# Layer 0 expert rows stored once by token and gathered by row number, instead of scattered into an array sorted by expert

### Which function is being tuned?

```python
def grouped_moe(h, router_w, router_b, w_gate, w_up, w_down):
    scores = jax.nn.sigmoid(jnp.einsum('nd,de->ne', h, router_w))
    ...
    # two experts of the best group of four, gates normalised
    gates = jnp.sum(jax.nn.one_hot(expert_idx, N_EXPERTS) * w[..., None], axis=1)
    out = jnp.zeros_like(h)
    for e in range(N_EXPERTS):
        a = jax.nn.silu(h @ w_gate[e]) * (h @ w_up[e])      # 1024 x 512 each
        out = out + gates[:, e:e + 1] * (a @ w_down[e])     # 512 x 1024
    return out
```

### What does the change do?

`h_by_expert` and its 17 zero stores are gone. In its place `h_by_token` (512 rows of 1024) is stored by four plain stores of 512 KB, each as soon as a tile of 128 tokens of h2 is ready. A new product on TensorE (`tokens_by_slot`: for each slot of a tile, one-hot of the slot within the tile, times one-hot of the tile weighted with the token's row number) gives a table of row numbers, 128 x 68; DVE adds the quarter 0 to 3 to each of four groups of 32 partitions. Each tile that is not picked on the chip is then gathered by one indirect load of 128 rows of 1 KB, whose row numbers GpSimd copies into a column of their own first. Only two tiles instead of four are picked on the chip. The zero stores of `y_by_expert` start earlier, from another buffer. The gate weights of the fourth expert are issued ahead of its up weights, behind the stores of h2 and the two picks. The numbers of slots for the last gather are clamped, so that rows held on the chip are not read from places that were never written.

```diff
@@ -34,7 +34,8 @@
 C_ID, C_COS, C_SIN, C_MASK, C_FOLD, C_COUNT = 0, 128, 256, 384, 640, 656
 C_PLACE = 788
 C_RANK = 789
-N_CONST = 805
+C_TOKEN = 805
+N_CONST = 809
 
 R_BEFORE, R_ONES, R_PREFIX = 0, 128, 256
 
@@ -53,6 +54,7 @@
         np.eye(P), cos2[0], cos2[1], sin2[0], sin2[1],
         np.where(j > i, MASKED, 0.0), np.where(i > j, MASKED, 0.0),
         (i % 32 == np.arange(16)), np.tile(np.arange(P + 4), (P, 1)), i % SLOTS + 1, np.tile(rank_constants(16), (P, 1)),
+        4 * (np.arange(4)[None, :] * P + i),
     ], axis=1).astype(np.float32)
     return consts
 
@@ -147,6 +149,7 @@
     FIRST = 4
     SUMMED = (4, 5)
     LATE = 5
+    PICKED = 2
     NZ = NTILE * SLOTS // P
     NLAST = 3
     YZ = (2 * NE - NLAST) * SLOTS // P
@@ -166,7 +169,7 @@
 
 
         mod_d = nc.dram_tensor("mod_rows", [DEPTH, 2, MODW], F32).ap()
-        hsort = nc.dram_tensor("h_by_expert", [NTILE * SLOTS, D], F32).ap()
+        hrows = nc.dram_tensor("h_by_token", [NALL * P, D], F32).ap()
         ysort = nc.dram_tensor("y_by_expert", [(NTILE + NLAST) * SLOTS, D], F32).ap()
 
 
@@ -375,13 +378,14 @@
         ae = qkbuf[0:2 * SLOTS, 7 * Q:8 * Q]
         ysb = [qkbuf[:, (8 + i) * Q:(9 + i) * Q] for i in range(2)] + [qkbuf[:, 640:640 + Q]]
         aTe = qkbuf[:, 2 * Q:2 * Q + P]
-        picked = qkbuf[:, 0:2 * Q].rearrange("p (t s) -> p t s", t=NALL)
-        zeros = qkbuf[:, 2560:3584]
+        picked = qkbuf[:, 0:Q].rearrange("p (t s) -> p t s", t=NALL)
+        slot_hot = qkbuf[:, 2560:2816].rearrange("p (k t s) -> p k t s", k=2, t=NALL)
+        tile_hot = qkbuf[:, 2816:2816 + 2 * NALL * NTILE].rearrange("p (k t n) -> p k t n", k=2, t=NALL)
 
         place_diag = qkbuf[:, 0:512]
         gate_diag = qkbuf[:, 1024:1536]
         hits = qkbuf[:, 1024:1536].rearrange("p (k t) -> p k t", k=2)
-        slots_equal = qkbuf[:, 1024:1792].rearrange("p (k t s) -> p k t s", k=2, t=NALL)
+        slots_equal = [qkbuf[:, 1024 + 256 * i:1280 + 256 * i].rearrange("p (k t s) -> p k t s", k=2, t=NALL) for i in range(PICKED)]
         onehot = qkbuf[:, 640:704].rearrange("p (t s) -> p t s", t=NX)
         equal = qkbuf[:, 704:832].rearrange("p (k t s) -> p k t s", k=2, t=NX)
         ones = qkbuf[:, 832:960]
@@ -396,6 +400,13 @@
         late_pos = mrow[:, 456:456 + 2 * NALL].rearrange("p (k t) -> p k t", k=2)
         late_moved = mrow[:, 464:464 + 2 * NX].rearrange("p (k t) -> p k t", k=2)
         late_rows = mrow[:, 472:472 + 2 * NX].bitcast(I32).rearrange("p (k t) -> p k t", k=2)
+        rows_at = mrow[:, 96:96 + NTILE].bitcast(I32)
+        row_at = [mrow[:, 480 + i:481 + i].bitcast(I32) for i in range(2)]
+        tile_of = mrow[:, 164:164 + 2 * NALL].rearrange("p (k t) -> p k t", k=2)
+        within = mrow[:, 172:172 + 2 * NALL].rearrange("p (k t) -> p k t", k=2)
+        token_row = mrow[:, 180:180 + NALL]
+        late_kept = mrow[:, 484:484 + 2 * NX].rearrange("p (k t) -> p k t", k=2)
+        late_place = mrow[:, 488:488 + 2 * NX].rearrange("p (k t) -> p k t", k=2)
         g2q = ybuf[:, 0:Q]
         place = mt[:, 30:31]
 
...
@@ -522,7 +534,7 @@
             return (l * len(range(r, NE, RING)) + use) * 16
 
         s_pick = Stage(sem('s_first_rows_chosen'), 2)
-        s_first = Stage(sem('s_first_rows_picked'), 4)
+        s_first = Stage(sem('s_first_rows_picked'), PICKED)
         s_hrow = [sem(f's_hrow_{i}') for i in range(2)]
         s_hT = lsem('s_hT')
         s_gu = lsem('s_gateup')
@@ -883,12 +895,12 @@
                         for i in parts:
                             sp.dma_start(*at[i]).then_inc(s_we[l % RING][i], 16)
 
+                    sp.wait_ge(s_hd, 16 * NT[l])
+                    sp.wait_ge(s_first.sem, s_first.at(l, s_first.total))
+                    load_fourth(GATE)
                     first = sp.value_load(tab[l][0:1, 1:2], min_val=0, max_val=NTILE)
                     sp.wait_ge(s_gu[l], first)
                     load_fourth(UP)
-                    sp.wait_ge(s_scat.sem, s_scat.at(l, 32 * NT[l]))
-                    sp.wait_ge(s_first.sem, s_first.at(l, s_first.total))
-                    load_fourth(GATE)
                     sp.wait_ge(s_d[l], first)
                     load_fourth(DOWN)
                     for j in range(1, RING):
@@ -963,21 +975,19 @@
                 if l == 0:
                     store_mod(2)
                     store_mod(4)
-                    pool.wait_ge(s_on.sem, s_on.at(0, NALL))
-                    nc.gpsimd.memset(zeros, 0.0).then_inc(s_zeros, 1)
-                    pool.wait_ge(s_zeros, 1)
-
-                    for n in range(NZ):
-                        pool.dma_start(hsort[n * P:(n + 1) * P, :], zeros).then_inc(s_hz, 16)
+                    pool.wait_ge(s_modw, 32 * n_stored(LATE))
+                    pl.link(nc.gpsimd.memset(mrow[:, :], 0.0))
                     for n in range(YZ, NZ):
-                        pool.dma_start(ysort[n * P:(n + 1) * P, :], zeros).then_inc(s_yz, 16)
+                        pool.dma_start(ysort[n * P:(n + 1) * P, :].rearrange("p (h n) -> p h n", h=2),
+                                       mrow[:, :].unsqueeze(1).broadcast_to([P, 2, MH])).then_inc(s_yz, 16)
                 for t in range(NT[l]):
                     pool.wait_ge(s_ss2.sem, s_ss2.at(l, t + 1))
                     inv_root(st[:, 3, t:t + 1], st[:, 2, t:t + 1], D).then_inc(s_r2.sem, 1)
-                if l == 0:
-                    store_mod(LATE)
-                    pool.wait_ge(s_hz, 16 * NZ)
-                    pool.wait_ge(s_yz, 16 * (NZ - YZ))
+                    if l == 0 and t == 2:
+                        store_mod(LATE)
+                    if l == 0 and t >= 1:
+                        pool.wait_ge(s_h2.sem, s_h2.at(l, t))
+                        pool.dma_start(hrows[(t - 1) * P:t * P, :], h2[:, t - 1, :]).then_inc(s_hd, 16)
 
                 if l + 1 == DEPTH:
                     nc.gpsimd.memset(ones, 1.0)
@@ -986,23 +996,33 @@
                     nc.gpsimd.memset(ysb[0], 0.0).then_inc(s_y[l], 1)
                     continue
 
-                pool.wait_ge(s_slot.sem, s_slot.at(l, 1))
-                for t in range(NT[l]):
-                    pool.wait_ge(s_h2.sem, s_h2.at(l, t + 1))
-                    for k in range(2):
-                        pool.indirect_dma_start(
-                            out=hsort, out_offset=bass.IndirectOffsetOnAxis(ap=posi[:, k, t:t + 1].bitcast(U32), axis=0),
-                            in_=h2[:, t, :], in_offset=None).then_inc(s_scat.sem, 16)
-                pool.wait_ge(s_scat.sem, s_scat.at(l, 32 * NT[l]))
-                pool.wait_ge(s_first.sem, s_first.at(l, s_first.total))
+                pool.wait_ge(s_h2.sem, s_h2.at(l, NT[l]))
+                pool.dma_start(hrows[(NT[l] - 1) * P:NT[l] * P, :], h2[:, NT[l] - 1, :]).then_inc(s_hd, 16)
+
+                def gather_rows(i):
+
+                    pool.indirect_dma_start(
+                        out=hrow[i], out_offset=None, in_=hrows.rearrange("t (q n) -> (t q) n", q=AHEAD),
+                        in_offset=bass.IndirectOffsetOnAxis(ap=row_at[i].bitcast(U32), axis=0)).then_inc(s_hrow[i], 16)
+
+                pool.wait_ge(s_inv, 3)
+                for i in range(2):
+                    nc.gpsimd.tensor_copy(row_at[i], rows_at[:, PICKED + i:PICKED + i + 1]).then_inc(s_col, 1)
+                pool.wait_ge(s_hd, 16 * NT[l])
+                for i in range(2):
+                    pool.wait_ge(s_col, i + 1)
+                    gather_rows(i)
                 pool.wait_ge(s_tot.sem, s_tot.at(l, 1))
                 pairs = pool.value_load(tab[l][0:1, NE + 1:NE + 2], min_val=NE - 2, max_val=NTILE // 2 - 4)
                 with pool.Fori(0, pairs) as n:
                     for i in range(2):
+                        pool.wait_ge(s_hrow[i], n * 16 + 16)
+                        pool.sem_inc(s_passed, 1)
+                        nc.gpsimd.tensor_copy(row_at[i], rows_at[:, bass.ds(n * 2 + (AHEAD + i), 1)]).then_inc(s_col, 1)
                         pool.wait_ge(s_hT[l], n * 2 + (3 + i))
-                        for q in range(AHEAD):
-                            pool.dma_start(hrow[i][q * SLOTS:(q + 1) * SLOTS, :],
-                                           hsort[bass.ds((n * 2 + (AHEAD + i)) * SLOTS, SLOTS), q * Q:(q + 1) * Q]).then_inc(s_hrow[i], 16)
+                        pool.wait_ge(s_col, n * 2 + (3 + i))
+                        pool.sem_inc(s_passed, 1)
+                        gather_rows(i)
                 load_rows(pool, l + 1)
                 load_small(pool, l + 1)
                 def row_of(k, t):
...
@@ -1061,6 +1082,8 @@
                     act.wait_ge(s_modt, n_turned(pair))
                 if n_stored(pair) > 0:
                     act.wait_ge(s_modw, 32 * n_stored(pair))
+                if pair == LATE:
+                    act.wait_ge(s_yz, 16 * (NZ - YZ))
                 nc.scalar.copy(mrow[:, :], mod_bank(pair)[:, :]).then_inc(s_mh, 1)
 
             def columns1(l, t):
...
@@ -1803,11 +1825,19 @@
```

(74 more changed lines are left out.)

### What did one profiled run look like?

How to read it: one execution, slowest core, us unless ns; L and a number is a source line. 1 busy time by engine, 2 the same in 40 slices (tenths; PEclk the granted TensorE clock), 3 DMA queues, 4 the chain that set the end, 5 groups by cost and what they waited for, 6 DMA issues and landing times.

```text
span 958.8 us, 22468 instructions
## 1 busy us (share of the span) xinstructions
PE 837.3 (87%) x8943; PEld 497.6 (52%) x8943; DVE 405.2 (42%) x894; ACT 158.2 (16%) x389; POOL 150.1 (16%) x277
## 2 busy tenths in 40 slices
PE   3799999989996999979887694999997999998565
PEld 2236544456444467747664362687653555554332
DVE  1123623567536243323322227544727555553232
ACT  2311001363021011101110011402502000000001
POOL 2300100002312334324331234000001000000000
PEclk9799999999997899989998888999998999997886
DMA  9999996851998899999999997396546899999994
GB/s 366 392 392 379 369 336 237 328 216 63 385 422 329 319 353 397 396 395 388 392 397 390 397 393 266 116 327 263 231 176 244 335 411 420 422 420 413 410 413 184
DMA packets 76249, 323.14 MB, mean 337 GB/s; under 512 B 10528, under 2 KB 28224, under 8 KB 45456
## 3 DMA queue, kind: packets, MB, share of 16 engines
q1 hardware_dynamic: 56544, 288.45, 76.4%
q0 software_dynamic: 12048, 28.41, 8.1%
q10 hardware_dynamic: 7584, 5.19, 1.8%
HBM read 297.30 MB, written 24.81 MB: 336 GB/s over the span
## 4 chain that ended last, share of the span: by engine, by line
DMA 48%; PE 42%; DVE 4%; ACT 2%; issue 2%; POOL 1%; another core or an unknown queue 0%; SPq 0%; DVEq 0%; ACTq 0%; POOLq 0%
DMA weight_ring<-in_w_up_dram 22%; DMA weight_ring<-in_w_gate_dram 20%; PE bank2to L1569 9%; PE bank L1484 7%; PE bank2to L1481 5%; DMA weight_ring<-in_w_mod_dram 5%; PE bank L1481 3%; PE bank L1697 3%; PE bank2to L1484 2%; PE bank2to L1340 2%; PE bank L1518 2%; PE bank2to L1438 1%; PE bank L1535 1%; DMA weight_ring<-in_w_in_dram 1%; ACT weight_ring L1163 1%
## 5 line engine op out<-in xcount | busy, mean ns | idle before, releaser
L1697 PE MATMUL bank<-weight_ring,qk_tokens 128*32 128x256 f32 x3824 | 254.4, 406 | 55.8 <-DMA weight_ring<-in_w_up_dram 53.0
L1697 PEld LDWEIGHTS bank<-weight_ring,qk_tokens 128*32 128x32 f32 x3824 | 149.5, 116 | 140.7 <-issue 86.6
L1709 PE MATMUL bank<-weight_ring,qk_tokens 128*32 128x256 f32 x1984 | 124.7, 390 | 0.0
L1004 POOL DMA_DIRECT2D qk_tokens<-h_by_expert x144 | 71.6, 497 | 166.0 <-DVE qk_tokens L2361 132.8
L1709 PEld LDWEIGHTS bank<-weight_ring,qk_tokens 128*32 128x32 f32 x1984 | 73.4, 114 | 40.7 <-issue 6.4
L1260 ACT ACTIVATE qk_tokens<-bank 64x256 f32<-64x256 f32 x62 | 23.3, 375 | 373.0 <-PE bank L1697 373.0
L1569 PE MATMUL bank2to<-weight_ring 128*128 128x512 f32 x192 | 84.7, 595 | 0.0
L2361 DVE STREAM_TRANSPOSE qk_tokens<-qk_tokens 128x256 f32<-128x256 f32 x36 | 23.6, 655 | 133.1 <-PE bank L1697 132.8
L940 POOL TENSOR_SCALAR row_stats<-row_stats 128x1 f32<-128x1 f32 x22 | 6.1, 277 | 441.2 <-ACT weight_ring L1320 209.5
L2369 DVE TENSOR_TENSOR qk_tokens<-qk_tokens,bank 64x256 f32<-64x256 f32 x62 | 26.2, 423 | 102.7 <-ACT qk_tokens L1260 101.6
L2392 DVE STREAM_TRANSPOSE qk_tokens<-qk_tokens 64x128 f32<-64x128 f32 x124 | 51.2, 413 | 32.4 <-PE bank L1709 27.1
(11 more groups left out here) (316 smaller groups left out, 864.5 us busy)
## 6 DMA issues: line engine op xcount, KB each, us to landing
weight_ring<-in_w_down_dram SPq DMA_DIRECT2D x64, 1024.0 KB, 7.9
weight_ring<-in_w_up_dram SPq DMA_DIRECT2D x63, 1024.0 KB, 8.0
weight_ring<-in_w_gate_dram SPq DMA_DIRECT2D x60, 1024.0 KB, 8.0
weight_ring<-in_w_mod_dram SPq DMA_DIRECT2D x23, 2048.0 KB, 9.9
weight_ring<-in_w_in_dram SPq DMA_DIRECT2D x12, 1024.0 KB, 9.0
h_by_expert<-qk_tokens POOLq DMA_DIRECT2D x17, 512.0 KB, 16.7
weight_ring<-in_w_out_dram SPq DMA_DIRECT2D x4, 2048.0 KB, 12.1
y_by_expert<-qk_tokens POOLq DMA_DIRECT2D x10, 512.0 KB, 38.7
```

The lines of the kernel that those rows point to most:

```text
L1004: pool.dma_start(hrow[i][q * SLOTS:(q + 1) * SLOTS, :], hsort[bass.ds((n * 2 + (AHEAD + i)) * SLOTS, SLOTS), q * Q:(q + 1) * Q]).then_inc( ...
L1697: mm = pe.matmul(gate_bank(l)[32 * g:32 * g + 32, 0:Q].rearrange("p (c f) -> p c f", c=2), hTe[:, k * SLOTS:(k + 1) * SLOTS], w.rearrange( ...
L1709: mm = pe.matmul(down_bank(l)[32 * g:32 * g + 32, 0:Q], aTe[:, k * SLOTS:(k + 1) * SLOTS], wdown(n)[:, k, g * Q:(g + 1) * Q], start=(k == ...
```

### What were the times without the change?

| what | value |
|---|---|
| time, median of 3 runs | 958.41 us (956.86 to 961.74) |
| span of the profiled execution | 958.8 us |
| mean granted TensorE clock | 0.938 |
| PE busy | 837.3 us (87%) |
| DVE busy | 405.2 us (42%) |
| ACT busy | 158.2 us (16%) |
| POOL busy | 150.1 us (16%) |
| bytes moved by DMA | 323.14 MB, mean 337 GB/s |
| chain that ended last | DMA 48%, PE 42%, DVE 4% |

### What was predicted before the run?

The prediction took weight traffic on full transfer engines (397 GB/s) as the bound in the layer 0 expert stage. Its terms, 5.3 + 2.5, about 7.8 us off 958.4, gave 950.5 us, range 943 to 957.

### What happened to the run time?

New time over old: 0.9865, so faster.

The kernel after takes 943.13 us (median of 6 runs, 941.89 to 945.36) against 957.22 us for the kernel before (6 runs, 953.34 to 961.74): ratio 0.9865, 95% interval 0.9845 to 0.9885. That is 14.1 us less; 950.5 had been predicted, from a sum of 7.8 us taken off the 958.4 of the first three runs.

A forecast was written before the change was run, and what follows sets the result against it.

The forecast's parts named there:

- the loop's gathers: Row loads of the expert loop's tiles: keep their bytes and have two tiles of lead, some 10 us; no gain counted.
- The early gate weights: Layer 0 expert stage: fourth expert's 2.1 MB of gate weights leave near 319, taking 5.3 us out of the weight stream.
- The scatter: Half of the 4.2 MB scatter goes, but ahead of 309 TensorE waits for no weights: counted as nothing.
- The fourth expert's up weights leaving 2.5 us earlier: Between tiles 0 and 1, picks of 3.5 us go and a one-hot product of about 1 us comes: 2.5 us gained.
- the rival that the prediction named: First indirect gathers, issued near 320, hold tile 2; later ones slow: 10 us lost, 961 us; slower 0.11, within 0.5% 0.21.
- The zeros: 8.9 MB of zero stores go, ahead of 309 where TensorE waits for no weights: counted as nothing.

### Why was the prediction right, and which of its terms were mis-sized?

The direction, the stage and the bound were right, and the time (943.13 us) lies just inside the range of 943 to 957. That it does is in part luck: the sum behind it was 7.8 us where 14.1 were measured, the largest part of the measured gain was not in it, and one of its two terms was not there.

**The main cause, missed: the form of the tiles' row loads.** A tile is 32 slots of one expert, and its token rows come from DRAM. The prediction said of the loop's gathers only that they keep their bytes, and counted nothing. With that part of the change alone, one indirect load of 128 rows of 1 KB in place of four plain loads of 32 rows each, the kernel before came down by 7.5 us, to 948.95 (ratio 0.9933, 0.9908 to 0.9959). The bytes were indeed the same, 4 MB from 350 to 540 us. What differed was everybody else's speed: with the four plain loads the engines carried 394 and 391 GB/s in two profiles, with the indirect load 414, and nearly all of the difference was weights (66.56 MB against 69.99). In a stage bound by weights, each per cent of that rate is time: from the first load of the expert after the fourth to the first load of layer 1, twelve experts, it was 213 us in the second profile of the kernel before (350.87 to 564.08), 204 with only the loads' form changed (348.39 to 552.42) and 206 in the kernel after (342.60 to 548.75).

**Which property of the plain loads is to blame stays open.** Fewer loads that fill all 128 partitions are not the cure by themselves: with one plain load over 128 partitions for each tile the kernel took 971.81 us, 15 more than before, at 362 GB/s. What goes with the rate in the three forms is packets for each tile: 48 at 414 GB/s, 126 at 394, 144 at 362. Small ones go with it as well: 3622, 4947 and 6131 packets under 512 B in the 190 us with the indirect load, the four plain and the one plain. Each packet of the weights took longer too: their queue's share of the 16 engines' 190 us, divided by its packets, is 280 ns, 293 ns and 314 ns in the same order. Part of the count in the four-load form is completion: the Trainium skill, "DMA: Bandwidth & Descriptors", section "Why a DMA increments its semaphore by 16 and not by 1", says that for a load issued by GpSimd all 16 engines post an increment whatever the shape. The trace agrees: 3 extra loads for each of 31 tiles make 1488 increments, and 1340 more packets under 512 B were counted in the 190 us, in which the other queues moved less. But the one-load form has no more increments than the indirect one and the worst rate, so they are not the reason by themselves. A correlation of three points isn't a mechanism.

**The early gate weights: a real gain, on a premise that was half wrong.** The prediction took 5.3 us for the 2.1 MB of the fourth expert's gate weights leaving near 319 us in place of waiting for the third tile, and read from one profile that the engines idled before that (76 GB/s from 330 to 335 us). They left at 319.27. With only their order put back the kernel took 946.97 us, 3.8 more than with it. But the idle stretch was that execution's own: in the second profile of the kernel before the engines were full up to 335 us (413 and 377 GB/s from 325), and the gate weights left at 333.32. The room came with the change: with it, and the old order of loads, the engines carried only 102 and 154 GB/s in the same ten microseconds. Part of that room stays unfilled either way: with the early load the DMA share from 330 to 335 us was still 0.61.

**The scatter, put at nothing for a wrong reason.** The scatter is the eight indirect stores, 4.2 MB, that put the rows into the array sorted by expert. The prediction counted nothing for it, because before 309 us TensorE waits for no weights. But it was issued from 310 to 320 us, inside the stage, and took much of the engines' time there. The queue of GpSimd's transfers, 310 to 335 us (packets, MB, share of the 16 engines), in the second profile of the kernel before and in the kernel after:

```profile
q0 software_dynamic: 1152, 4.19, 41.5%
...
q0 software_dynamic: 288, 0.92, 9.7%
```

Without it there is room for the early gate weights. Its going was worth little more than that. The kernel before with only the loads' form changed still scatters; the kernel after with the old order of loads doesn't, and took 2.0 us less (946.97 against 948.95), with layer 1's first load at 552.14 and 552.42.

**The fourth expert's up weights leaving 2.5 us earlier: wrong.** They leave when the third tile is through gate and up, and two picks less on TensorE were to bring that forward. That term took 337.35 us as their time of leaving, from one profile in which tile 0 had gaps between its matmuls and lasted 10 us. A second profile of the same kernel shows tile 0 in 3.6 us and the up weights at 330.05. After the change they left at 331.17, not earlier at all. The time of the two picks (3.6 us) was given back before the third tile. TensorE after, and DVE's waits from 315 to 345 us (us in total, times, longest):

```profile
315.38 1.05 PE L1833 MATMUL bank2to<-qk_tokens 128*32 128x68 f32 x15
...
316.33 3.62 PE L1719 MATMUL bank<-weight_ring,qk_tokens 128*32 128x256 f32 x61
321.08 3.66 PE L1719 MATMUL bank<-weight_ring,qk_tokens 128*32 128x256 f32 x64 [1.14 <-DVE qk_tokens L2412]
...
327.46 3.66 PE L1719 MATMUL bank<-weight_ring,qk_tokens 128*32 128x256 f32 x64 [0.99 <-DVE qk_tokens L2412]
...
DVE qk_tokens L2404 <- PE bank L1719: 6.0, 2, 3.0
DVE qk_tokens L2404 <- DMA qk_tokens<-h_by_token,modulation_sums: 4.4, 1, 4.4
```

Tile 0 started 2.0 us later than in the second profile of the kernel before (316.2 against 314.26), 1.05 us of it for the new one-hot product. TensorE then stood 1.14 us before tile 1, in the place of a pick that used to fill that time, and 0.99 us before tile 2, whose rows, the first gathered ones, DVE turned late. Those rows are the first half of the rival that the prediction named (late first gathers hold tile 2). They were late, but cost TensorE about 1 us and not 10: of DVE's 4.4 us of waiting only the last 1.5 lie behind the end of tile 1's matmuls (324.74), which DVE waits for anyway. The later gathers were not slow: they landed in 6.3 us, with two tiles of about 5 us ahead of them.

The kernel before had a larger wait of this kind, in its second profile: its scatter had to land before the first row load left (335.03), so tile 4 stood 7.7 us. In the first profile, where everything in front was 7 us later, it stood 0.3. The first load of the expert after the fourth waits for the tiles ahead of it, and left at 348.19 and 350.87 before and at 342.60 after.

**The zeros: right.** 8.9 MB less written was counted as nothing. With the 17 stores put back the kernel took 944.46 us (ratio to the kernel before 0.9885, 0.9836 to 0.9934), no difference from 943.13 that the interval can show. A cost of one or two us isn't excluded. TensorE waited for no weights in the time that they filled (234 to 300 us).

**What isn't settled.** Of the 14.1 us, the loads' form explains 7.5 and the early gate weights 3.8. The other 2.8 or so are within reach of the runs' spread. Between the kernel before with the new loads alone and the kernel after with the old order of loads, which differ in all the rest (scatter, zeros, two picks less, earlier first row loads), lie 2.0 us, and the ranges of the two overlap (946.89 to 953.02 and 945.59 to 948.59). No run has the scatter, the picks or the earlier row loads alone.

### What carries over to other kernels?

In a stage where the transfer engines are full, a small transfer can cost more than its bytes or its own share say: look at what the large queue gets per microsecond of its share, with and without it. Here 4 MB of rows among 75 MB, in another form, were worth half of what the change gained. Before a term is read from a gap in a stage, on TensorE or on the transfer engines, take a second profile of the same kernel: here the gaps that carried one term and the premise of the other were one execution's. When a wait ends with a transfer, look at what else its engine waited for in that time: here 4.4 us of waiting for rows cost TensorE 1. Work taken away where no engine waits for its queue, here 8.9 MB of zeros, brought nothing that the runs can tell.

### What did the runs show that was not expected?

- A plain load of 128 KB over 128 partitions, issued by GpSimd with the source as 4 x 32 pieces of 1 KB, took 9.3 us to land (median of 30) with the whole stream at 362 GB/s; the indirect load of the same rows landed in 6.3 us (median of 32, kernel after) with the stream at 413 GB/s.
- GpSimd's issue was shorter as well: one indirect load took 0.97 us, four plain ones 2.2 us.
- The same kernel, profiled twice, had its first expert tile in 10 us once and in 3.6 us once, and yet reached the stream's end only 3.3 us apart (567.34 and 564.08): the start of a stage that then runs into a full queue is a poor measure of its end.
